# Key and value sums kept free of the root of x until their end, with another stream order and another split of PSUM banks

**Trace summary.** One profiled execution on the slowest core, in us unless ns is written; L12 is line 12 of the kernel. 1 busy time (PEld: TensorE's weight loads), 2 busy tenths in 40 slices (PEclk: granted clock), 3 DMA queues, 4 the chain that ended last, 5 costly groups with the idle time before them and its releaser, 6 DMA issues.

```text
span 616.6 us, 8813 instructions; the slowest of 8 cores (600.3 to 616.6 us)
## 1 busy us (share of the span) xinstructions
PE 514.6 (83%) x3020; PEld 287.6 (47%) x3020; DVE 283.0 (46%) x437; ACT 141.1 (23%) x245; POOL 21.8 (4%) x20
## 2 busy tenths in 40 slices
PE   1974999999999779899993968989999899976652
PEld 0532676766667544455431433544655455422110
DVE  1037475563644433246466664563455332553113
ACT  2553244143132330010152422311114010000001
POOL 0010120011010100000000000000000000000000
PEclk9985999999999899999995987989999899999997
DMA  8999999999798959999989655556998988999981
GB/s 223 334 338 341 326 331 338 323 323 276 259 299 260 326 146 323 333 336 335 340 281 300 217 200 195 171 199 236 302 313 297 315 291 294 275 338 337 342 307 36
DMA packets 25353, 175.03 MB, mean 284 GB/s; under 512 B 3232, under 2 KB 3424, under 8 KB 5088
## 3 DMA queue, kind: packets, MB, share of 16 engines
q1 hardware_dynamic: 23664, 167.27, 82.2%
q10 hardware_dynamic: 1648, 7.21, 4.2%
HBM read 173.95 MB, written 0.52 MB: 283 GB/s over the span
## 4 chain that ended last, share of the span: by engine, by line
PE 57%; DMA 19%; DVE 12%; issue 7%; ACT 4%; DVEq 0%; SPq 0%; ACTq 0%
DMA raw<-in_stream 18%; PE ps L508 15%; PE ps L549 11%; PE ps L538 6%; PE ps L493 5%; PE ps L616 3%; PE ps L605 3%; PE ps L622 3%; DMA x<-in_x 2%; PE ps L639 1%; PE ps L544 1%; PE ps L623 1%; PE ps L727 1%; DVE w L944 1%; PE ps L707 1%
## 5 line engine op out<-in xcount | busy, mean ns | idle before, releaser
L508 PE MATMUL ps<-raw,own 128*64 128x512 f32 x480 | 123.7, 634 | 7.7 <-ACT hi L807 3.6
L549 PE MATMUL ps<-w,hi 128*128 128x512 f32 x192 | 63.3, 411 | 0.0
L493 PE MATMUL ps<-raw,small 128*2 128x256 f32 x768 | 53.0, 397 | 8.7 <-DMA raw<-in_stream 5.6
L538 PE MATMUL ps<-hi,w 128*128 128x288 f32 x256 | 56.5, 313 | 4.0 <-DVE lo L1031 4.0
L508 PEld LDWEIGHTS ps<-raw,own 128*64 128x64 f32 x480 | 30.3, 142 | 55.6 <-issue 53.7
L538 PEld LDWEIGHTS ps<-hi,w 128*128 128x128 f32 x256 | 41.4, 193 | 17.1 <-issue 17.0
L508 PE MATMUL ps<-raw,m_F 128*64 128x512 f32 x128 | 31.0, 601 | 19.4 <-DMA raw<-in_stream 19.4
L1037 DVE TENSOR_TENSOR ckv<-ps,ckv 128x1024 f32<-128x1024 f32 x21 | 25.7, 1222 | 38.0 <-PE ps L549 37.9
L549 PEld LDWEIGHTS ps<-w,hi 128*128 128x128 f32 x192 | 34.9, 192 | 15.6 <-issue 9.2
L538 PE MATMUL ps<-lo,w 128*128 128x288 f32 x128 | 38.2, 298 | 0.0
L549 PE MATMUL ps<-w,lo 128*128 128x512 f32 x96 | 38.1, 397 | 0.0
(11 more groups left out here) (216 smaller groups left out, 706.3 us busy)
## 6 DMA issues: line engine op xcount, KB each, us to landing
raw<-in_stream SPq DMA_DIRECT2D x151, 1024.0 KB, 12.9
x<-in_x SPq DMA_DIRECT2D x4, 1536.0 KB, 17.7
w_uk<-in_w_uk ACTq DMA_DIRECT2D x1, 2048.0 KB, 17.2
w_uv<-in_w_uv ACTq DMA_DIRECT2D x1, 2048.0 KB, 12.6
bias_bc<-in_bias_bc ACTq DMA_DIRECT2D x15, 128.0 KB, 8.3
blob<-in_blob SPq DMA_DIRECT2D x1, 640.0 KB, 31.9
kpe_raw<-in_w_kpe SPq DMA_DIRECT2D x1, 512.0 KB, 30.3
kv_rows<-in_kv_rows SPq DMA_DIRECT2D x1, 512.0 KB, 25.0
```

What stands on the lines that cost most here:

```text
L493: ins_ = mm(ps[32 * k:32 * k + 2, bank, 0:MC], silu_c[:, 4 * a + k, :], raw[:, u % RAWS, k * MC:k * MC + MC], start=a == 0, stop=a == 3)
L508: ins_ = mm(ps[row:row + OWN, bank, :], tokens[:, k, :], raw[:, u % RAWS, k % 2 * N:k % 2 * N + N], start=k < 2, stop=k >= 2 * UNITS_OF[ki ...
L538: ins_ = mm(ps[:, b + half, 0:HALF], wk[:, w_part, col:col + P], h[x_part][:, rows], start=kk == 0 and n == 0, stop=kk == 1 and n == 2)
L549: ins_ = mm(ps[:, b + t, :], h[x_part][:, rows], wk[:, w_part, kk * N:kk * N + N], start=kk == 0 and n == 0, stop=kk == 1 and n == 2)
```

**Old kernel.**

- time, median of 3 runs: 615.59 us (614.55 to 619.63)
- the profiled execution: 618.39 us, span of its slowest core 616.6 us
- spans of the eight cores: 600.3 to 616.6 us, mean granted clock 0.938 to 0.949
- PE busy: 514.6 us (83%)
- DVE busy: 283.0 us (46%)
- ACT busy: 141.1 us (23%)
- POOL busy: 21.8 us (4%)
- DMA moved: 175.03 MB, 284 GB/s in the mean
- weight stream: 151 transfers of 1024 KB, 82.2% of the DMA engines' span

**Task.**

```python
shift, scale, gate = split(silu(c) @ w_ada + b_ada, 3)        # the same for ctx with c_ctx
h   = rmsnorm(x, norm_g) * (1 + scale) + shift                # 512 tokens x 2048
h_c = rmsnorm(ctx, norm_g) * (1 + scale_c) + shift_c          # 256 tokens x 2048
z = h @ w_in + b_in     # c_q, c_kv, k_pe, gate_a, q_s, k_s, v_s, gate_b, mg_a, mg_b
q = rmsnorm(c_q) @ w_uq;  kv = rmsnorm(c_kv) @ w_ukv          # latent attention, 8 heads
a_heads = softmax(q . k_all * scale) @ v_all                  # 768 keys, rotary on 64 dims
b_heads = softmax over |i-j| <= 128, context and sink         # 16 heads of 64, 4 kv groups
y = sigmoid(mg_a) * ((a_heads * silu(gate_a)) @ w_ba) + sigmoid(mg_b) * ((b_heads * silu(gate_b)) @ w_bb)
out = rmsnorm(x + gate * (y @ w_out), final_g)
```

**Change tried.**

- **Root of x.** h is no longer made. ScalarE writes the high part of x * (1 + scale) * norm_g straight into hi, VectorE the low part, both without the root. The shift is carried as four more token columns beside x (keys, values and the rotary key) and, for ckv, as a product of the two shift columns with the raw weights, added up in one row. At the end the sums are multiplied by the root and the shift's part and the bias are added (kv_fix, kv_add, ckv_fix, kpe_f, kpe_add). The squares are summed on GpSimd, and TensorE adds them over the partitions in one job (rms) after 48 others. The core's own tokens are normalised and modulated in two calls on a small tile (own).
- **Loads.** x comes in 8 parts between the units of the stream, not in 4 ahead of it; the tables of constants come at transfer 38.
- **Order.** ksv and ckv stand behind their round's shift, scale and gate; all of gate stands ahead of cq; qs, gb, uq and ga change places.
- **Banks.** Modulation rows and the ckv row take turns in banks 4 to 7, jobs have two pairs (banks 0 to 3) in place of three, own-token chunks have banks 6 and 7.
- **Steps.** A job stands at step 11 + 11j/6 in place of 11 + 2j up to the 48th and 3 steps apart behind it, so the last of them is at step 128, not 152. The windowed attention begins at step 135, not 161; the scores of the latent attention at 193, not 198.
- **Softmax.** VectorE only takes the reciprocal of the row sum; ScalarE multiplies the probabilities (swa_norm, mla_norm). ScalarE also does the normalisation of ckv (ckv_norm); kv_norm_g is applied at the transposes and at the latent values.

```diff
 for _m in range(ROUNDS):
-    STREAM += run_of("shift", _m, 4) + [("ksv", 0, _m), ("ckv", 0, _m)] + run_of("scale", _m, 4)
+    STREAM += run_of("shift", _m, 4) + run_of("scale", _m, 4)
     if _m:
         STREAM += run_of("gate", _m - 1, 4)
-STREAM += run_of("cq", 0, 8) + run_of("gb", 0, 8) + run_of("gb", 1, 8) + run_of("qs", 0, 8) + run_of("qs", 1, 8)
-STREAM += run_of("uq", 0, 2) + run_of("ga", 0, 4) + run_of("uq", 1, 2) + run_of("ga", 0, 8, 4) + run_of("uq", 2, 2) + run_of("ga", 1, 8)
+    if _m == ROUNDS - 1:
+        STREAM += run_of("gate", _m, 4)
+    STREAM += [("ksv", 0, _m), ("ckv", 0, _m)]
+for _x in (("cq", 0), ("qs", 0), ("gb", 0), ("qs", 1), ("gb", 1)):
+    STREAM += run_of(*_x, 8)
 for _c in range(8):
     STREAM += run_of("mg", _c, 8)
-STREAM += run_of("gate", 7, 4)
+    if _c < 3:
+        STREAM += run_of("uq", _c, 2)
+    if _c == 3:
+        STREAM += run_of("ga", 0, 8) + run_of("ga", 1, 8)
...
-def job_step(j):
-    lead = min(j, 48)
-    return JOB0 + 2 * lead + 3 * (j - lead)
+def job_step(m, i):
+    j = JOB_NO[m, i]
+    return JOB0 + 11 * j // 6
...
+X_BEFORE = {1: 0, 5: 1, 11: 2, 18: 3, 25: 4, 31: 5, 36: 6, 40: 7}
+for _g, _m in X_BEFORE.items():
+    plan(2 * _g + 2, "x", _m)
...
-S0_AT = _e + 9
+S0_AT = max(_e + 7, last_unit("qs", 0) + 6)
 for _t in range(SWA_TILES):
     _s = S0_AT + 9 * (_t // 2) + 3 * (_t % 2)
     if _t % 2 == 0:
         plan(_s - 2, "keys2", _t // 2, dve=1)
     plan(_s, "swa_scores", _t, act=2, dve=1)
     plan(_s + 5, "swa_probs", _t, act=1, dve=-3)
+    plan(_s + 3, "swa_norm", _t)
...
+        def row_bank(kind, c):
+
+            return 4 + ROT_NO[kind, c] % 4
...
-            return 2 * (j % 3)
-
-        def job_out(j):
-
-            m, i, b = j // JOBS, j % JOBS, job_banks(j)
+            return 2 * (j % 2)
...
+            for g in range(U_END // 2):
+                if g in X_BEFORE:
+                    load_x(X_BEFORE[g])
+                if g == 3:
+                    sp.dma_start(kpe_raw[:, :, :], ins["w_kpe"]).then_inc(kpe_in, 16)
...
+                if kind == "ckv":
+
+
+                    bank = row_bank("ckv", a)
+                    if ROT_NO["ckv", a] >= 4:
+                        pe.wait_ge(*row_read(*ROT[ROT_NO["ckv", a] - 4]))
+                    pe.wait_ge(col_out, ROW_NO["shift", a] + 1)
+                    wait_raw(u)
+                    for half in range(2):
+                        for k in range(2):
+                            p = 64 * half + 32 * k
+                            ins_ = mm(ps[p:p + 2, bank, 0:MC], shift[:, 2 * a + k, :],
+                                      raw[:, u % RAWS, k * N + half * MC:k * N + half * MC + MC], start=True, stop=True)
+                    return ins_
...
+                if j >= 2:
+                    pe.wait_ge(kv_out, j - 1)
+                if m == "rms":
+                    pe.wait_ge(sq_added, KT)
+                    pe.wait_ge(const_made, 1)
+                    mm(ps[:, b, :], ones[:, :], sq_sum[:, 0:N], start=True, stop=True)
+                    mm(ps[:, b + 1, 0:CTX], ones[:, :], sq_sum[:, N:TOK], start=True, stop=True)
+                    for t in range(KB_MLA):
+                        ins_ = mm(ps[:, b + 1, CTX + t:CTX + t + 1], sq_sum[:, t * P:t * P + P], ones[:, 0:1], start=True, stop=True)
+                    ins_.then_inc(kv_full, 1)
+                    return
...
+                    elif stage == "row_bc":
+                        pe.wait_ge(sel_made, 2)
+                        pe.wait_ge(row_added, ROUNDS)
+                        pe.wait_ge(col_out, len(ROWS))
+                        pe.wait_ge(const_made, 2)
+                        tb_start(stage)
+                        for v in range(2):
+                            for half in range(2):
+                                c0 = half * MC
+                                mm(ps[:, 4 + v, c0:c0 + MC], sel[:, half, v, :], row_acc[:, :], start=True, stop=False)
+                                ins_ = mm(ps[:, 4 + v, c0:c0 + MC], ones[0:1, :], kv_bias[0:1, c0:c0 + MC], start=False, stop=True)
+                        ins_.then_inc(tb_full, 1)
...
-            pe.wait_ge(const_made, 1)
-            for k in range(KT):
-                pe.wait_ge(squared, k + 1)
-                mm(ps[:, 0, :], ones[:, :], sq[:, k % 2, 0:N], start=k == 0, stop=k == KT - 1)
-                mm(ps[:, 1, 0:CTX], ones[:, :], sq[:, k % 2, N:TOK], start=k == 0, stop=k == KT - 1).then_inc(sq_summed, 1)
...
-                        act.wait_ge(x_normed, i + 1)
-                        act.wait_ge(scale_ready, m + 1)
-                        if m >= HS:
-                            act.wait_ge(kv_full, JOBS * (m - HS + 1))
+                        m, kk = i // 2, i % 2
+                        if kk == 0:
+                            if m >= HS:
+                                act.wait_ge(kv_full, JOB_NO[m - HS, 7] + 1)
+                            act.wait_ge(shift_in, m + 1)
+                            act.copy(hi[:, m % HS, :, TOK:XC], x[:, i:i + 2, TOK:XC])
+                            act.wait_ge(scale_ready, m + 1)
+                        act.activation(hi[:, m % HS, kk, 0:SEQ], x[:, i, 0:SEQ], ACT.Copy, scale=scale1[:, i, 0:1])
+                        act.activation(hi[:, m % HS, kk, SEQ:TOK], x[:, i, SEQ:TOK], ACT.Copy, scale=scale1[:, i, 1:2]).then_inc(h_hi, 1)
...
+                    elif stage == "rms":
+                        act.wait_ge(kv_out, RMS + 1)
+                        act.activation(rstd[:, :], rstd[:, :], ACT.Sqrt).then_inc(x_root, 1)
+                    elif stage == "kv_add":
+                        acc = (k_raw, v_f)[i // 2][:, i % 2, :]
+                        act.wait_ge(kv_scaled, i + 1)
+                        act.activation(acc[:, 0:WIN], acc[:, 0:WIN], ACT.Identity, bias=acc[:, KEYS:KEYS + 1])
+                        act.activation(acc[:, WIN:KEYS], acc[:, WIN:KEYS], ACT.Identity, bias=acc[:, KEYS + 1:KEYS + 2]).then_inc(kv_added, 1)
...
+                    elif stage == "swa_norm":
+                        act.wait_ge(swa_inv, i + 1)
+                        act.activation(sprob[:, i % 2, :], sprob[:, i % 2, :], ACT.Copy, scale=row_inv[:, i % 2:i % 2 + 1]).then_inc(swa_prob, 1)
+                    elif stage == "mla_norm":
+                        act.wait_ge(mla_inv, i + 1)
+                        act.activation(prob[:, i % 2, :], prob[:, i % 2, :], ACT.Copy, scale=row_inv[:, i % 2:i % 2 + 1]).then_inc(mla_prob, 1)
...
+                    elif stage == "own":
+
+                        ks = slice(8 * i, 8 * i + 8)
+                        shape = [P, 8, OWN]
                         dve.wait_ge(x_rstd, 3)
-                        tt(x[:, i, :], x[:, i, :], rstd[:, :], ALU.mult).then_inc(x_normed, 1)
+                        dve.wait_ge(scale_ready, 4 * i + 4)
+                        n = edge(tt(own[:, ks, :], own[:, ks, :], rstd[:, OWN0:OWN0 + OWN].unsqueeze(1).broadcast_to(shape), ALU.mult))
+                        after(n)
+                        n = edge(tt(own[:, ks, :], own[:, ks, :], scale1[:, ks, 0:1].broadcast_to(shape), ALU.mult))
+                        after(n)
+                        tt(own[:, ks, :], own[:, ks, :], shift[:, ks, 0:1].broadcast_to(shape), ALU.add).then_inc(own_ready, 1)
+                    elif stage == "shift_cols":
+                        dve.wait_ge(x_in[i], 16)
+                        dve.wait_ge(col_out, ROW_NO["shift", i] + 1)
+                        ks = slice(2 * i, 2 * i + 2)
+                        dve.tensor_copy(x[:, ks, TOK:XC].rearrange("p k (r v) -> p k r v", v=2),
+                                        shift[:, ks, :].unsqueeze(2).broadcast_to([P, 2, 2, 2])).then_inc(shift_in, 1)
+                    elif stage == "ckv_row":
+                        src = ps[:, row_bank("ckv", i), 0:MC]
+                        dve.wait_ge(w_used, PLAIN_NO[AT["ckv", 0, i]] + 1)
+                        if i:
+                            dve.wait_ge(row_added, i)
+                            tt(row_acc[:, :], src, row_acc[:, :], ALU.add).then_inc(row_added, 1)
+                        else:
+                            dve.tensor_copy(row_acc[:, :], src).then_inc(row_added, 1)
...
-                        tt(lo[:, i, :], x[:, i, :], f(hi[:, i // 2 % HS, i % 2, :]), ALU.subtract).then_inc(h_lo, 1)
+                        if kk == 0:
+                            tt(lo[:, i:i + 2, TOK:XC], x[:, i:i + 2, TOK:XC], f(hi[:, m % HS, :, TOK:XC]), ALU.subtract)
+                        stt(lo[:, i, 0:SEQ], x[:, i, 0:SEQ], scale1[:, i, 0:1], f(h[:, 0:SEQ]), ALU.mult, ALU.subtract)
+                        stt(lo[:, i, SEQ:TOK], x[:, i, SEQ:TOK], scale1[:, i, 1:2], f(h[:, SEQ:TOK]), ALU.mult, ALU.subtract).then_inc(h_lo, 1)
...
+                    elif stage == "kv_fix":
+                        acc, cols = (k_raw, v_f)[i // 2][:, i % 2, :], slice(KEYS, KEYS + 2)
+                        dve.wait_ge(kv_out, JOB_NO[7, i] + 1)
+                        dve.wait_ge(x_rstd, 3)
```

(184 more changed lines are left out.)

328 lines of the change are left out of this document (145 added, 183 removed).

**Outcome.** The kernel now needs 3.8% more time.

| | before | changed |
|---|---|---|
| time, median of 4 runs | 616.36 us (614.55 to 619.63) | 640.00 us (639.70 to 640.99) |
| ratio, 95% interval | | 1.038 (1.033 to 1.043) |
| span of the profile's core | 616.6 us | 639.4 us |
| PE busy | 514.6 us | 515.1 us |
| DVE busy | 283.0 us | 296.7 us |

The account below looks back on a forecast made before the run. It took TensorE's 514.6 us of work and 175.03 MB of loads (about 517 us), poorly overlapped, as bounds. First latent score at 380 us, then 187 us plus about 5, gave 572 us, 8 in 10 between 550 and 600.

Parts of the forecast that it names:

- the term for the time up to the first latent score: Start to first latent-attention score: first job at 27 us, about 320 us of TensorE work, 25 to 40 us of waits: 380 us.
- 27 us for the first job: Start of the jobs: needing first modulation rows and two slices of x, about 8 MB, they begin some 32 us earlier.
- 320 of TensorE's work: Up to the first latent score: TensorE was busy some 340 us before; without the sums of squares about 320.
- 33 of waits in the windowed attention and behind the jobs: Waits remaining in the windowed attention and behind the jobs, given as 25 to 40 us, putting the first score at 380.
- the 18.7 of the prediction: Matmuls for the sums of squares: 18.7 us removed from TensorE, half of them in time it had to spare.
- what the prediction called small: Work added on the way to the first score: added products, corrections and eight ckv rows, called small without a figure.
- 5 for five more steps: From first latent score to end: the earlier 187 us nearly unchanged, five more steps ahead of the end adding about 5.
- The rival: Jobs on two bank pairs wait 1 us each for VectorE, 65 jobs, plus 15 us in corrections: 625 us; slower 0.07.

**Why the prediction was wrong.**

It forecast 572 us, faster; measured were 640.0 against 616.4, ratio 1.038. Single edits are told below by the median span of cores 4 to 7, which is 635.3 us for the changed kernel and 607.7 for the kernel before.

**The main cause.** Once in a round VectorE has two weight splits and the low parts of the next two slices in its queue ahead of an eviction, that of the rotary-key job or of a value job: 8.6 us of work in one bunch, in the round shown, behind 3.4 us of waiting for ScalarE. Jobs had two pairs of PSUM banks, so TensorE could pass one job and then stood still, with waits of 10.0, 8.8 and 6.6 us as the longest; the stream of weights stood as well once its ring was full (DMA share 0.80 in the jobs' stage, 0.94 before). In the stage of the jobs TensorE was idle for 41.5 us in place of 14.1, at a mean clock of 0.92 in place of 0.98. With nothing altered but the order on VectorE (and GpSimd's share of one split, which moves along), so that the evictions go ahead of the low parts and between them, cores 4 to 7 took 607.3 us in place of 635.3, level with the kernel before. So the order costs 28 us, the whole of the loss by this measure.

**The step that failed** was the term for the time up to the first latent score, and in it the waits above all. The prediction put that score at 380 us: 27 us for the first job, 320 of TensorE's work, 33 of waits in the windowed attention and behind the jobs. It took the jobs themselves as free of waits and did not lay VectorE's queue at the end of a round beside TensorE's. It came at 445.2 us. The 65 us are made up so:

- The first job started at 34.5 us, not 27: +7.5. The core had loaded 9.9 MB by then (286 GB/s over 34.5 us), where the prediction counted about 8, and TensorE waited 21.5 us for the stream. The kernel before started its first job at 57.3 us, not at the 59.57 that the prediction took, so the gain was 22.8 us, not 32.
- The work behind the first job was 233.5 + 114.3 = 347.8 us, not 320: +28. The kernel before had been busy for 364.4 us up to its first score, and not some 340, and for 331.7 of them behind its first job. Its sums of squares lay wholly ahead of that job, where their removal shortens nothing that comes after; they took 24.0 us, as the 18.7 of the prediction are those of 512 columns alone. So 320 was 12 us too little before anything was added. The other 16 came with the change: what the prediction called small took 13.0 us (seven of the eight ckv rows 4.3, spreading their sum and the bias over the tokens 5.6, the job for the sum of squares 3.1), the lower clock behind the waits about 7 (with the order mended, work in the jobs' stage fell from 233.5 to 226.3 us), and the modulation rows, query chunks and own-token units ahead of the score took 6.0 less.
- Waits were 62.9 us, not 33: +30. The prediction had put nothing for waits within the jobs, and there TensorE was idle for 41.5 us; with the order mended it was idle for 18.7 us there and 40.4 in all.

With the order mended the first score came at 416 us and the end at 607.6 us. So the order accounts for 29 of the 65 us; the other 36 stay without it and alone leave next to no gain. The 572 us were out of reach for this kernel by more than one cause.

**What was right.** From the first score to the end the prediction took the 187 us of before and 5 for five more steps, 192 us; it was 194.2. The bytes stayed as they were, 174.58 MB after 175.03.

**The rival.** The prediction's other side was: two pairs make each job wait 1 us for VectorE, which is in order and makes the low parts too, and corrections behind the jobs cost 15 us; 625 us. The engine and the low parts in its order were right, the pattern was not. It isn't a little at every job: two pairs in the kernel before cost under 1 us in all (608.9 against 608.3 us). It is one long queue per round. New waits of 15 us behind the jobs don't show either: between the last job and the first score TensorE was idle for 136 - 114.3 = 21.7 us, and before for 119 - 92.8 = 26.2. That stage now has 19 more units to fill its waits, so what the corrections cost by themselves was not separated.

**GpSimd's adds.** Taking the squares off TensorE put 2.0 us adds on GpSimd, two in a round, just where VectorE makes the low parts. A low part of 256 columns takes 0.47 us alone and up to 2.07 us beside such an add; one of 512 columns 0.74 alone and up to 2.32. Evictions, which read one operand from PSUM, took 0.95 us (772 columns, beside GpSimd's share of a split) and 1.21 us (1024 columns, beside an add), as without GpSimd. With the adds cut to 16 columns cores 4 to 7 took 622.3 us in place of 635.3, and with the order mended the adds were still worth 6.5 us. With both edits the whole kernel took 605.1 us against 614.4, ratio 0.984 (0.981 to 0.987), but that kernel leaves most of the sum of squares out. The Trainium skill says in "GPSIMD Engine Reference", section "1. Specifications", that GpSimd's SBUF interfaces are shared with VectorE, with contention for VectorE instructions in a two-port mode or with two SBUF inputs; the trace agrees, as the low parts read x and hi from SBUF and the evictions only one operand.

**More room for jobs.** With three pairs, and two banks for the rows in place of four, cores 4 to 7 took 627.6 us. The wait of 28 us then stood in front of modulation rows, for whose columns VectorE comes to read behind the same bunch.

**Left open.** What moving the scaling of the probabilities to ScalarE is worth by itself was not tried. Between the last job and the first score ScalarE's busy time rose from 35.2 to 53.1 us and VectorE's from 69.9 to 76.7, in a stage that also has more units, so the traces do not separate it. Nor was it tried how early VectorE could make the low parts now that they no longer need the root, nor what the 3.4 us in which VectorE waits for ScalarE ahead of the bunch are worth: with the order mended that wait stays, at 3.4 to 4.9 us.

**What to carry to other kernels.**

Before an early start is booked as a gain, write down what the slowest consumer of the freed buffers has in its queue at the end of each round, in order, and compare the length of that queue with the work that the producer can do on its remaining buffers: here 8.6 us against one job of 3 us. An engine that is busy for 46% of the span can still be the cause of the longest waits. And work taken off the bounding engine counts only if it stood behind the point from which the sum is made; if it stood in time that is saved already, it is counted twice.

**What the runs showed of the hardware.**

- Beside GpSimd's add of 128x768 float32 a VectorE instruction with two SBUF operands took 2.06 us where it takes 0.47 alone (256 columns), a factor of 4.4; one with a PSUM operand wasn't slowed (1.21 us for 1024 columns in both cases).
- Which of the two engines is held up went with the order of their starts. VectorE's split of 128x576 took 1.73 us when it started 0.03 us behind GpSimd's share of the split (at 112.08 us in the kernel before), and 0.76 us, nearly as alone, when it started 0.03 us ahead of it (at 115.94 us in the changed kernel).
- The granted clock was down behind each long wait of TensorE: 0.55, 0.50 and 0.50 in the 5 us behind waits of 10.0, 6.6 and 8.8 us, so at or near the lower of its two levels (1.2 GHz). A job of 12 matmuls behind the wait of 6.6 us took 5.46 us, where the one ahead of that wait, at a granted clock of 1.00, took 2.98. In the jobs' stage this was worth about 7 us of busy time.
